# A two-layer hybrid decoder trunk: the setup of the first FFN by width halves, and its first two steps written as one

**Profiler page.** How to read it: one execution, slowest core, us unless ns; L and a number is a source line. 1 busy time by engine, 2 the same in 40 slices (tenths; PEclk the granted TensorE clock), 3 DMA queues, 4 the chain that set the end, 5 groups by cost and what they waited for, 6 DMA issues and landing times.

```text
span 1414.4 us, 18710 instructions
## 1 busy us (share of the span) xinstructions
PE 1359.7 (96%) x7413; PEld 1144.7 (81%) x7413; DVE 1004.4 (71%) x1475; ACT 698.5 (49%) x997; POOL 1.2 (0%) x9
## 2 busy tenths in 40 slices
PE   3799999999999999999999999999999999999998
PEld 2688888999877887888888888889987778788886
DVE  5787885587987757777766788766889767667443
ACT  2534443654666447333455434465456654643342
POOL 0000000000000000000000000000000000000000
PEclk9999999999999999999999999999999999999999
DMA  9998985564443544898827899728334355287550
GB/s 335 323 330 288 323 298 178 156 178 150 135 153 134 204 149 163 297 312 297 308 80 244 305 319 317 268 70 239 129 134 170 135 178 181 94 297 234 179 178 30
DMA packets 209927, 300.30 MB, mean 212 GB/s; under 512 B 11911, under 2 KB 145807, under 8 KB 209840
## 3 DMA queue, kind: packets, MB, share of 16 engines
q1 hardware_dynamic: 206872, 296.49, 61.9%
q10 hardware_dynamic: 2968, 2.62, 0.6%
HBM read 298.00 MB, written 1.07 MB: 211 GB/s over the span
## 4 chain that ended last, share of the span: by engine, by line
PE 87%; DVE 5%; ACT 4%; issue 3%; DMA 2%; SPq 0%; DVEq 0%; ACTq 0%
PE ps L1370 25%; PE ps L1372 25%; PE ps L1371 25%; PE ps L1383 2%; PE ps L1555 2%; DMA arena<-in_ada_w 1%; PE ps L1445 1%; PE ps L1527 1%; ACT w_hi L583 1%; PE ps L1766 1%; PE ps L1576 1%; PE ps L1410 1%; DVE x L959 1%; DVE arena L1174 1%; DVE w_lo L875 0%
## 5 line engine op out<-in xcount | busy, mean ns | idle before, releaser
L875 DVE TENSOR_TENSOR w_lo<-w_raw,w_hi 128x2048 fp32r<-128x2048 f32 x204 | 466.3, 2288 | 147.5 <-ACT w_hi L583 147.4
L583 ACT ACTIVATE w_hi<-w_raw 128x2048 fp32r<-128x2048 f32 x204 | 389.8, 1911 | 184.4 <-PE ps L1372 144.9
L1370 PE MATMUL ps<-w_hi,h_hi 128*128 128x512 f32 (+2 forms) x1056 | 407.7, 386 | 9.5 <-DVE h_lo L927 9.5
L1372 PE MATMUL ps<-w_hi,h_lo 128*128 128x512 f32 (+2 forms) x1056 | 400.0, 379 | 0.0
L1371 PE MATMUL ps<-w_lo,h_hi 128*128 128x512 f32 (+2 forms) x1056 | 399.8, 379 | 0.0
L1370 PEld LDWEIGHTS ps<-w_hi,h_hi 128*128 128x128 f32 x1056 | 200.5, 190 | 47.5 <-issue 10.2
L1372 PEld LDWEIGHTS ps<-w_hi,h_lo 128*128 128x128 f32 x1056 | 200.1, 189 | 37.7
L1371 PEld LDWEIGHTS ps<-w_lo,h_hi 128*128 128x128 f32 x1056 | 200.6, 190 | 34.4
L1370 PE MATMUL ps<-w_hi,act_hi 128*128 128x512 f32 x480 | 191.3, 398 | 0.0
L1371 PE MATMUL ps<-w_lo,act_hi 128*128 128x512 f32 x480 | 189.6, 395 | 0.0
L1372 PE MATMUL ps<-w_hi,act_lo 128*128 128x512 f32 x480 | 189.4, 395 | 0.0
(11 more groups left out here) (201 smaller groups left out, 1298.7 us busy)
## 6 DMA issues: line engine op xcount, KB each, us to landing
arena<-in_ada_w SPq DMA_DIRECT2D x52, 1024.0 KB, 7.5
w_raw<-in_w_in SPq DMA_DIRECT2D x104, 512.0 KB, 4.4
w_raw<-in_ffn_w_gate SPq DMA_DIRECT2D x88, 512.0 KB, 3.9
w_raw<-in_ffn_w_up SPq DMA_DIRECT2D x88, 512.0 KB, 5.3
w_raw<-in_ffn_w_down SPq DMA_DIRECT2D x88, 512.0 KB, 4.5
arena<-in_ada_w SPq DMA_DIRECT2D x40, 512.0 KB, 6.4
w_raw<-in_w_branch SPq DMA_DIRECT2D x24, 512.0 KB, 4.6
w_raw<-in_w_out SPq DMA_DIRECT2D x16, 512.0 KB, 4.1
```

The costliest lines, as they stand in the source:

```text
L583: act.activation(w_hi[:, u % RING, :], w_raw[:, u % RAW, :], ACT.Copy).then_inc(hi_ready, 1)
L875: dve.tensor_tensor(w_lo[:, u % RING, :], w_raw[:, u % RAW, :], w_hi[:, u % RING, :].bitcast(F32), ALU.subtract).then_inc(lo_ready, 1)
L1370: pe.matmul(out_, lh, rh, start=first, stop=False, skip_group_check=True)
L1372: return pe.matmul(out_, ll, rh, start=False, stop=last, skip_group_check=True)
```

**Timings so far.**

- Time, median of 3 runs: 1415.23 us (1414.24 to 1416.01)
- The profiled execution's own time: 1416.17 us
- Its span in the profile: 1414.4 us
- PE busy: 1359.7 us (96%)
- DVE busy: 1004.4 us (71%)
- ACT busy: 698.5 us (49%)
- DMA moved: 300.30 MB, mean 212 GB/s
- PE's share of the chain that ended last: 87%
- PE busy in 0 to 24 us / 24 to 48.3 us: 4.19 us / 10.65 us

**Reference program.**

```python
# D_MODEL 1024, SEQ 256, DEPTH 2, D_FF 2816, all float32
def swiglu(h, w_gate, w_up, w_down):
    return (jax.nn.silu(h @ w_gate) * (h @ w_up)) @ w_down

def sandwich(x, mod, i, ln_pre, ln_post, fn, res_w):
    shift, scale, gate = mod[:, i, 0][:, None, :], mod[:, i, 1][:, None, :], mod[:, i, 2][:, None, :]
    h = rms_norm(x, ln_pre[i]) * (1 + scale) + shift
    return x + res_w * gate * rms_norm(fn(h), ln_post[i])

c_act = jax.nn.silu(c)
for l in range(DEPTH):
    mod = (c_act @ ada_w[l] + ada_b[l]).reshape(bsz, N_SUB, 3, D_MODEL)
    x = sandwich(x, mod, 0, ln_pre[l], ln_post[l],
                 lambda h: swiglu(h, ffn_w_gate[l, 0], ffn_w_up[l, 0], ffn_w_down[l, 0]), FFN_RES)
    x = sandwich(x, mod, 1, ...)   # token mixing: three kinds of attention, merged by gates
    x = sandwich(x, mod, 2, ...)   # a second FFN
```

**Change tried.** The setup's 16 pieces now each hold 512 columns of the shift and 512 of the scale: pieces 0 to 7 give both for the first half of the width, 8 to 15 for the second. There are five piece buffers. The second and third weight units swap places (GA0, GA1, GB0, GB1, D0), and PE runs GA0 and GA1 on the first half of h before it turns the second half's sums into columns; step 1 accumulates in banks 0 and 2. A few products whose results nobody reads stand around the columns on PE. ACT and DVE have steps 0 and 1 in one hand-written order, in which the last two of the gate's sums move to step 2; the first load of the next modulation waits for all eight. The tables are issued by ACT after steps 4, 5 and 6. `unit_parts` calls `ffn_unit(q, l == 0 and f == 0)`.

```diff
+        first_raw = [region(2 * MOD + i * D, D) for i in range(4)] + [region(5120, D)]
...
 
-        def ffn_unit(q):
-
+        def ffn_unit(q, opening):
+
+            if opening and q in (1, 2):
+                return ("GA", "GB")[q - 1], 2 - q
             if q < 2:
                 return ("GA", "GB")[q], 0
...
 
-                if n >= 4:
-                    sp.wait_ge(ada_done, n - 3)
-                b, k = n // KC, n % KC
-                sp.dma_start(ada_raw[:, n % 4, :],
-                             A["ada_w"][0, k * P:k * P + P, b * D:b * D + D]).then_inc(ada_full[n % 4], 16)
+                if n >= FIRST:
+                    sp.wait_ge(ada_done, n - FIRST + 1)
+                h, k = n // KC, n % KC
+                sp.dma_start(first_raw[n % FIRST].rearrange("p (b x) -> p b x", b=2),
+                             A["ada_w"][0, k * P:k * P + P, 0:2 * D].rearrange("p (b x) -> p b x", b=2)[:, :, h * HALF:h * HALF + HALF])\
+                    .then_inc(ada_full[n % FIRST], 16)
...
                 if k >= 4:
                     sp.wait_ge(gate_sums, k - 3)
                 else:
-                    sp.wait_ge(ada_done, 13 + k)
-                sp.dma_start(ada_raw[:, k % 4, :], A["ada_w"][0, k * P:k * P + P, 2 * D:3 * D]).then_inc(ada_gate[k % 4], 16)
-
-            for n in range(4, 8):
+                    sp.wait_ge(ada_done, (12, 13, 14, 16)[k])
+                sp.dma_start(ada_raw[:, (k + 1) % 4, :], A["ada_w"][0, k * P:k * P + P, 2 * D:3 * D]).then_inc(ada_gate[k % 4], 16)
+
+            for n in range(4, 7):
                 first_modulation(n)
             load(0, 0)
-            for n in range(8, 12):
+            for n in range(7, 9):
                 first_modulation(n)
             load(0, 1)
+            for n in range(9, 12):
+                first_modulation(n)
+            load(0, 2)
             for n in range(12, 16):
                 first_modulation(n)
-            load(0, 2)
+            load(0, 3)
             for k in range(4):
...
                                  .rearrange("(c p) n -> p c n", p=P)).then_inc(ada_half[half], 16)
 
-                for q in range(3 if start else 0, FFN_UNITS):
+                for q in range(4 if start else 0, FFN_UNITS):
                     load(l, k0 + q)
                     if start and 6 <= q < 10:
                         first_gate(q - 2)
                     if start and q == 11:
-                        sp.wait_ge(gate_sums, 6)
-                    if start and q == 12:
-                        sp.wait_ge(gate_sums, 8)
...
+            def bias_load(i):
+
+                if i == 0:
+                    act.wait_ge(scratch_out, 16)
+                act.dma_start(bias[:, HEADS * i:HEADS * i + HEADS, :],
+                              bass.AP(tensor=A["scratch"].tensor, offset=i * 8 * 384, ap=[[1, P], [384, 8], [1, 256]])).then_inc(setup_in[2], 16)
...
+                def first_steps():
+
+                    act.wait_ge(gu_done, 1)
+                    silu(0, 0)
+                    act.wait_ge(unit_used, used(0, 0) + 2)
+                    silu(0, 1)
+                    hi_parts(0, AHEAD)
+                    act.wait_ge(gu_done, 2)
+                    act.wait_ge(act_done, 1)
+                    silu(1, 0)
+                    turned(0)
+                    hi_parts(0, AHEAD + 1)
+                    act.wait_ge(unit_used, used(0, 0) + 3)
+                    act.wait_ge(act_done, 2)
+                    silu(1, 1)
+                    for k in range(2, 5):
+                        hi_parts(0, AHEAD + k)
+                    turned(1)
+                    hi_parts(0, AHEAD + 5)
 
                 def step(j, end, units):
...
+                    if not opened and j in (4, 5):
+                        bias_load(j - 4)
+                    if not opened and j == 6:
+                        mask_loads()
 
...
             for t in range(TOK):
                 rms_of_x(0, 0, t)
-            for t in range(TOK):
                 scale_x(0, 0, t)
             hi_parts(0, 0)
+            act.wait_ge(first_mods, 3)
+            for q in range(2):
+                round_quarter(0, 0, 0, q)
+            for q in range(2):
+                shift_quarter(0, 0, 1, q)
+                round_quarter(0, 0, 1, q)
             hi_parts(0, 1)
-            act.wait_ge(scratch_out, 16)
-            sc = A["scratch"]
-            for i in range(2):
-                act.dma_start(bias[:, HEADS * i:HEADS * i + HEADS, :],
-                              bass.AP(tensor=sc.tensor, offset=i * 8 * 384, ap=[[1, P], [384, 8], [1, 256]])).then_inc(setup_in[2], 16)
-            for dst, src in ((neg_tri, "k_negtri"), (causal01, "k_causal01"), (causal_neg, "k_causalneg")):
-                act.dma_start(dst[:, :], A[src]).then_inc(const_in, 16)
-            act.dma_start(cmp_neg[:, :, :], A["k_cmpneg"]).then_inc(const_in, 16)
-            act.dma_start(cmp_01[:, :, :], A["k_cmp01"]).then_inc(const_in, 16)
-            act.dma_start(sink[:, :, :].rearrange("p l h -> p (l h)"),
-                          A["attn_sinks"].rearrange("l h -> (l h)").unsqueeze(0).to_broadcast([P, DEPTH * HEADS])).then_inc(const_in, 16)
+            hi_parts(0, 2)
+            act.preload_act_table_set(SILU)
+            hi_parts(0, 3)
             act.wait_ge(mod_made, mods_before(0, 0))
-            high_h(0, 0, 0)
-            high_h(0, 0, 1)
-            hi_parts(0, 2)
-            hi_parts(0, 3)
-            act.preload_act_table_set(SILU)
+            for q in (2, 3):
+                shift_quarter(0, 0, 0, q)
+                round_quarter(0, 0, 0, q)
+            for q in (2, 3):
+                round_quarter(0, 0, 1, q)
...
+                def first_steps():
+
+                    for t in range(TOK):
+                        gate_times_up(0, t)
+                    lo_parts(0, AHEAD)
+                    turned_low(0)
+                    for t in range(TOK):
+                        gate_times_up(1, t)
+                    lo_parts(0, AHEAD + 1)
+                    gate_sum(0)
+                    lo_parts(0, AHEAD + 2)
+                    gate_sum(1)
+                    lo_parts(0, AHEAD + 3)
+                    gate_sum(2)
+                    gate_sum(3)
+                    lo_parts(0, AHEAD + 4)
+                    turned_low(1)
+                    gate_sum(4)
+                    lo_parts(0, AHEAD + 5)
+                    gate_sum(5)
+
                 def step(j, units, sums=lambda pair: None):
-                    n = (l * 2 + f) * FSTEPS
                     for t in range(TOK):
-                        dve.wait_ge(silu_done, n * 2 + j * 2 + t + 1)
...
                         ins.then_inc(ada_sums, 1)
 
-                for j in range(FSTEPS - 1):
+                opened = l > 0 or f > 0
...
                 else:
...
+                cols = ps[:, FIRST_BANK[h], 256:256 + KC]
+                c0 = 4 * h
+                dve.wait_ge(setup_pe, 9 + h)
+                made.counted(dve.tensor_tensor(modc[:, 0, c0:c0 + 4], cols[:, 0:4], adab_t[:, c0:c0 + 4], ALU.add))
+                made.done(dve.tensor_tensor(modc[:, 0, KC + c0:KC + c0 + 4], cols[:, 4:8], adab_t[:, KC + c0:KC + c0 + 4], ALU.add))
+                made.done(dve.scalar_tensor_tensor(out=mod_a[:, 0, c0:c0 + 4], in0=modc[:, 0, KC + c0:KC + c0 + 4], scalar=1.0,
+                                                   in1=ln_t[:, 0, c0:c0 + 4], op0=ALU.add, op1=ALU.mult))
+
+            for n in range(4):
                 first_sum(n)
+            dve.wait_ge(setup_pe, 2)
+            dve.tensor_copy(vec[0:8, :, 0:384], ps[0:8, 4:6, 0:384]).then_inc(setup_dve, 1)
             dve.wait_ge(setup_pe, 8)
             dve.tensor_copy(ln_t[:, 0, :], ps[:, 6, 0:48])
             dve.tensor_copy(ln_t[:, 1, :], ps[:, 6, 64:112])
             dve.tensor_copy(adab_t[:, :].rearrange("p (l r) -> p l r", l=2),
                             ps[:, 6, 128:384].rearrange("p (l r) -> p l r", l=2)[:, :, 0:72])
             dve.tensor_copy(pos_t[:, :, :], ps[0:DH, 6, 384:512].rearrange("p (l r) -> p l r", l=2)).then_inc(setup_dve, 1)
-            for n in range(8, 10):
-                first_sum(n)
+            dve.wait_ge(setup_dve, 4)
+            first_sum(4)
             for t in range(TOK):
                 invert_x(0, 0, t)
                 scale_high(0, 0, t)
+            first_sum(5)
+            first_sum(6)
             lo_parts(0, 0)
-            for n in range(10, 14):
+            first_sum(7)
+            first_sum(8)
+            first_shift_gain(0, Own(dve, first_mods))
+            for q in range(2):
+                shift_quarter(0, 0, 0, q)
+            for q in range(2):
+                low_quarter(0, 0, 0, q)
+            first_sum(9)
+            for q in range(2):
+                low_quarter(0, 0, 1, q)
+            first_sum(10)
+            lo_parts(0, 1)
+            for n in range(11, 16):
                 first_sum(n)
-            lo_parts(0, 1)
-            for n in range(14, 16):
```

(170 more changed lines are left out.)

**Outcome.** Run time stayed within half a per cent, up by 0.24%.

Over 17 runs of each, the kernel with the change took 1418.73 us (1414.45 to 1421.67) against 1415.71 us (1413.09 to 1416.35): a ratio of 1.0024, with a 95% interval of 1.0018 to 1.003. It is slower by 3.0 us, where 11 us of gain were forecast. The profiled execution took 1418.57 us.

The account below looks back on a forecast made before the run. PE was taken to bound the kernel, 96% busy, with the setup standing ahead of it. The terms summed as 1415.2 - 11 - 1.5 + 1.5 = 1404.2, stated as 1404.0 us, range 1400.0 to 1409.0.

Parts of the forecast that it names:

- 11 us of gain: Whole kernel: from 1415.2 us to likeliest 1404.0 us; faster by over 0.2% was given a chance of 0.93.
- The gain of the setup: Setup: GA0 and GA1 run before the second half of h, so PE resumes with GB0 11 to 13 us ahead.
- the forecast 47 to 49: Setup: the second half of h ready at 47 to 49 us, about where PE began GA0 before.
- The first half of h was to be ready near 30 us: Setup: first half of h ready near 30 us, leaving 17 us for the 11 us of two weight units.
- I expect PE to wait 1 to 2 us around D1 or D2: Down projections of steps 1 and 2: PE waits 1 to 2 us, where DVE also waits for the first modulation load.
- the term of 1.5 us in the sum: The +1.5 us in the forecast's sum, for PE's expected wait of 1 to 2 us around D1 or D2.
- The strongest way to slower: Steps 0 to 2: DVE's and SP's mutual waits and ACT's mask issues stall PE by 14 us together, giving 1418 us.
- slower by over 0.2%: Whole kernel: the outcome of a time more than 0.2% above the kernel before, given a chance of 0.03.
- hidden in steps 4 to 6: Steps 4 to 6, DMA over 90% busy: ring and slack should hide the tables' 2.3 MB.
- the 1404 that the sum gave: Whole kernel: the forecast's sum of 1404.2 us, stated as 1404.0 us, with 1.5 us added back.

**Why the prediction was wrong.**

The main cause of the outcome: the hand-written order of steps 0 and 1 puts DVE's first gate sum (the first of the eight sums of the modulation's gate) late, and SP, which issues in order, waits for it with the weight loads behind it. SP issues nothing from 54.4 to 65.0 us, the DMA engines move 3 GB/s from 60 to 66 us, and PE gives back 11.7 of the 12.3 us that the new setup had won. The weight unit that comes late for it holds up DVE's next gate sums, and with them SP once more, from 69.9 to 78.2 us. With the waiting piece loads moved behind later weight loads, and nothing else, the kernel took 1408.4 us; with the gate sums moved ahead on DVE, and nothing else, 1408.7 us; with the change as it was 1418.7 us.

Point by point:

- The gain of the setup was forecast as 11 to 13 us, from two weight units of work (5.5 us each) moved ahead of the second half of h, and a PE that no longer starts at half pace. It was 12.27 us by the end of step 1. The second half's products began at 49.60, a little behind the forecast 47 to 49. From there to the second silu of step 1 PE took 11.7 us, where it had taken 25.2 us from its first product before. The gain was right.
- The first half of h was to be ready near 30 us; PE began on it at 31.61.
- The step that failed is "I expect PE to wait 1 to 2 us around D1 or D2", the term of 1.5 us in the sum. The mechanism was named beside it, SP blocking on gate loads that wait for sums, and DVE waiting for the first modulation load behind all eight. The size was wrong: PE was idle for 7.7 us, five times the term, and with the slower clock behind it the lead fell by 11.7 us. Of these 11.7 us PE was idle for 4.42 ahead of D1 (the down projection of step 1), 2.24 us ahead of D2 (that of step 2) and 1.1 us in between, and lost 3.4 us to a lower clock; 0.6 us is unaccounted for. What was missed is when the first gate sum would end. Before, it ended at 63.4 us and the load of a gate piece that waits for it left at 63.45, 1.1 us after unit 6 (the seventh of the 1 MB weight units) had been issued. Unit 7 then waited until 66.47 for its buffer, so the same order of SP's loads cost nothing. The change brought unit 6 forward to 53.9 and left the sum's end at 65.0. The same wait was then 10.6 us long, with units 7 and later behind it. With the piece loads moved behind later weight loads unit 7 left at 59.96, when its buffer came free, so 5.4 of the 10.6 us were a delay of unit 7.
- No price at all was set on the clock. PE idled for 4.4 us ahead of D1, and the stretch from 84 to 87 us was granted 0.57 of full clock, that is mostly 1.2 GHz and not 2.4. It idled for 2.24 us ahead of D2, and the stretch from 108 to 111 us was granted 0.59. With the piece loads moved, PE had no such waits and was granted 1.00 throughout. The Trainium skill ("TensorE: Matmul & The Clock Gate", Part 1) has TensorE's clock gate at either half or full rate and reports matmuls slowed behind waits for DMA. The trace agrees: from 84 to 86 us and from 108 to 110 us the granted clock was 0.50, and the two waits were for a DVE result that late loads had held up.
- The strongest way to slower was said to be SP's and DVE's waits on each other and mask issues on ACT, 14 us together, giving 1418 us. The time came out there, in part by luck. The first part is the cause, but it took 11.7 us and not 14, and the rest came in other stages. The second part isn't: the six mask and constant issues took 0.39 to 0.45 us each after step 6, and PE then waited 0.36 us. A kernel slower by over 0.2% had been given a chance of 0.03.
- The bias tables and masks were to be hidden in steps 4 to 6. Between steps 4 and 10 the kernel slipped by 1.4 us, and with them back in the setup that slip was gone but 5 us of lead went too: 1422.0 us. So their move was worth about 3 us, and wasn't the trouble.

With the piece loads moved and DVE's first sums of the next modulation one place later, PE had no idle time left from 60 to 120 us, and the kernel took 1406.1 us (1403.2 to 1409.3), near the 1404 that the sum gave with 1.5 us of stalls. Open is the last part of the measured difference: at step 10 the change is 0.8 us behind, at the end 2.4 us in the two profiled executions. The rest arises in later stages that the diff doesn't touch, where the offset goes from +1.31 in layer 0's second FFN to -0.25 and then to +2.3 in layer 1's two. It wasn't settled whether that is more than the spread of single executions, which is 7 us for the changed kernel. All four variants of the changed kernel lose 1.4 to 4.2 us between layer 1's first FFN and its second too, against the one trace of the kernel before.

**What to carry to other kernels.**

An engine that issues loads in order holds every load behind the one that waits. When work is moved forward, list for each wait in that queue when its condition comes true in the new order: a wait that was 1.1 us long with the old timing, and held up nothing, was 10.6 us long here, though SP's code at that point hadn't changed. Then compare it with what the next load would have waited for in any case: a free buffer came 5.4 us before SP could use it. A lead won at the start is only worth what the feeding queue can follow, so look for stretches with idle DMA in a phase that streams weights. And price a stall of PE higher than its length: here 7.7 us idle brought 3.4 us of slow clock with it, 1.7 us behind each of the two waits of 4.42 and 2.24 us and none behind the one of 1.06 us.

**What the runs showed of the hardware.**

The time that ACT spends on issuing one DMA varies. In the setup the issue of the first mask took 2.34 us; after step 6 it took 0.39 us, in the timeline of the changed kernel, and with the tables back in the setup 5.34 us, the last line:

```profile
172.27 0.39 ACTq L681 DMA_DIRECT2D neg_tri<-in_k_negtri  x1
172.69 0.45 ACTq L681 DMA_DIRECT2D causal<-in_k_causal  x1
```
```profile
34.62 5.34 ACTq L681 DMA_DIRECT2D neg_tri<-in_k_negtri  x1
```

Busy DMA engines alone don't explain it: their share was 0.95 from 31 to 32 us before and 1.13 from 172 to 173 us after. In both slow cases ACT had just issued the two bias tables, of 1 MB each. Whether that is the reason wasn't tested.

Semaphore waits of loads are paid by the issuing engine. The Trainium skill ("DMA: Bandwidth & Descriptors", Anatomy of one DMA — SWDGE (gpsimd) path) says that any semaphore wait happens on the issuing sequencer before dispatch. The trace agrees for SP's queue: one waiting load left the 16 DMA engines at 3 GB/s from 60 to 66 us while the 1 MB of unit 7 stood behind it, though its buffer was free from 59.86 us on.
